# Loading ScalarE's function tables by hand in a two-layer hybrid transformer kernel

## The chip, the cores and the metric

The kernel runs on one core of one Trainium2 chip. The metric is the device time of one launch in microseconds (us). A core has five engines that run side by side and wait for one another with semaphores: TensorE (PE, with its weight loads as PEld), VectorE (DVE), ScalarE (ACT), GpSimd (POOL) and SyncE (SP, which here only issues DMAs). ScalarE evaluates functions such as Exp, Ln, Silu and Tanh from a table set that has to be loaded first, by an instruction of its own (ACT_TABLE_LOAD). One set is active at a time.

## The reference

Two layers over 256 context tokens and 256 latent tokens of width 1024. In each layer a normed and modulated input is projected to three branches, whose gated outputs are merged; a mixture of 16 experts follows.

```python
def rms_norm(x, g):
    y = xf * lax.rsqrt(jnp.mean(xf * xf, axis=-1, keepdims=True) + EPS)
...
# GLA branch: gates by log_sigmoid, chunk scan with exp(b), exp(-b) of running sums
return (jax.nn.log_sigmoid(logits) / GLA_GATE_TEMP).reshape(*hs, GLA_DK)
...
# SSD branch
xbc = jax.nn.silu(dwconv_centred(p['ssd_xbc'], lp['ssd_conv_w'], lp['ssd_conv_b']))
dt = jax.nn.softplus(raw.astype(F32) + lp['ssd_dt_bias'][d].astype(F32))
yz = y * jax.nn.silu(z)
...
# attention
p = jnp.exp(s - m)
...
gates = jax.nn.sigmoid((p['merge'] + lp['gate_b'].reshape(-1)).astype(F32))
```

The two comment lines with a branch's name stand for longer code. The router takes a sigmoid of 16 logits per token and picks two experts; an expert is a gated MLP with Silu.

## The kernel before

All work is float32, and each engine's program is written out by hand: five functions (`pe_layer`, `dve_layer`, `act_layer`, `pool_layer` and SP's stream) issue their instructions in the order in which they run, and semaphores tie them together. Nothing reorders them. A layer goes through these stages:

- **Norm 1.** For each of four tiles of 128 tokens, `act_norm` on ScalarE takes the sum of squares (Square), then `rms` takes Ln and Exp for the reciprocal root. VectorE scales the rows (L1629, `dve_scale_rows`), TensorE transposes them (L880), VectorE modulates them (L1636), and the projections start (L869, `pe_group`). In layer 1 VectorE first combines the previous layer's expert outputs (L2139 to L2142), tile by tile.
- **Projection groups.** `pe_group` fills one of two PSUM banks with 16 or 32 matmuls; ScalarE or VectorE empties it and frees it. The stream of groups (xbc, dt, qk, v, z, merge gates) is laid between the steps of the branches, to keep TensorE busy while the others work.
- **SSD.** Convolution with Silu (L1619), softplus of dt (L1377 to L1379: Abs, Exp, Ln), then the scan with Exp (L1463).
- **GLA.** Softplus of the gates (L1377 to L1379 again, 128x2048), then a loop over four chunks t. In each, TensorE runs `running(t+1)` (L1003, running sums) and one or two z groups (L869; two a step in layer 0, one in layer 1; in the last step merge gates take their place). Meanwhile VectorE turns the sums into b (L1836 to L1845, signals `b_done`), ScalarE takes exp(b) and exp(-b) (L1479, L1480), VectorE makes q and k from them (L1850, L1851), TensorE transposes k (L1020), ScalarE copies the transposes out (L1487), and TensorE multiplies them into the state (L1027). ScalarE's `act_z` (L1393, Silu of the z groups) or `act_gates` (L1407, Tanh) stands in its order between L1480 and L1487. After the loop come two small exponentials (L1489, L1490, which wait for `btm_ready`), a run of VectorE work that ends in L1895, and then TensorE's L1059.
- **Attention**, with one Exp a head (L1526), the branch norms in its middle, and merge gates (Tanh).
- **Merge and norm 2.** Output projection, residual (L1970), `act_norm` again, transposes (L880), router logits (L887), the logits' Exp (L1564), routing on VectorE, a scatter and a gather of token rows by POOL, and the experts (L1210, L1235), whose weights SP streams. Expert 0's last weights are asked for when the first gather has landed.

Of the kernel before, what the change touches and what calls it, by code (L numbers as in the profile page):

```python
# [237 lines left out]
def build(nc, I, out):  # L238
    loads, groups, find = plan()
    with ExitStack() as ctx:  # L240
# [223 lines left out]
                self.eng.wait_ge(self.sem, self.n)  # L464

        alink = None

        def tiles_of(l):
            return plan_layer(l)[0]
# [892 lines left out]
        def act_norm(act, l, which, n, t):  # L1362

            if n:
                act.wait_ge(s(f"ss{which}", l), count(f"ss{which}", l, n))
            act.activation(junk, xb[:, t, :], ACT.Square, accum_out=sumsq[:, t:t + 1]).then_inc(s(f"ss{which}", l), 1)
            act.wait_ge(s(f"ss{which}", l), count(f"ss{which}", l, n + 1))
            rms(act, sumsq[:, t:t + 1], rstd[:, t:t + 1], D).then_inc(s(f"rs{which}", l), 1)

        def rms(act, src, dst, n):  # L1370

            alink(act.activation(dst, src, ACT.Ln, scale=1.0 / n, bias=eps_t[:, 0:1]))
            return act.activation(dst, dst, ACT.Exp, scale=-0.5)

        def softplus_of_minus_abs(act, ap, src):

            alink(act.activation(ap, src, ACT.Abs))  # L1377
            alink(act.activation(ap, ap, ACT.Exp, scale=-1.0))
            return act.activation(ap, ap, ACT.Ln, bias=1.0)  # L1379
# [7 lines left out]
        def act_z(act, l, step):  # L1387
            for n, index in z_groups(l, step) if step < TT else []:
                act.wait_ge(stream_full, filled(l, "z", index))
                if n >= 2:  # L1390

                    act.wait_ge(s("yz_ready", l), count("yz_ready", l, n - 1))
                act.activation(zs[n % 2], ps[:, bank_of(l, "z", index), :], ACT.Silu).then_inc(free["act"], 1)  # L1393

        def act_r(act, l, t):

            act.wait_ge(stream_full, filled(l, "r", t))
            act.activation(kv[:, t].rearrange("p a b c -> p (a b c)"), ps[:, bank_of(l, "r", t), :], ACT.Silu)\
                .then_inc(free["act"], 1)

        def act_gate(act, l, index):

            act.wait_ge(stream_full, filled(l, "gate", index))
            a, b = span_of(l)
            dst = gate_home(l, *index)
            n = index[0] * KO + index[1]
            act.activation(dst, shaped(ps[:, bank_of(l, "gate", index), 0:b - a], dst), ACT.Tanh, scale=0.5,  # L1407
                           bias=Cl("gate_b")[:, n:n + 1]).then_inc(free["act"], 1)

# [4 lines left out]
        def act_layer(act, l):  # L1414
# [2 lines left out]
            t0 = tiles[0]  # L1417
            if l == 0:
                act.wait_ge(cond_in, 16)
                act.activation(cond[:], cond[:], ACT.Silu).then_inc(cond_ready, 1)  # L1420
                act.wait_ge(s("x_in", 0), count("x_in", 0, 16 * TT))
                act.wait_ge(s("eps_set", 0), count("eps_set", 0, 1))
            else:
                act.wait_ge(s("x_final", l - 1), count("x_final", l - 1, 1))
            for t in range(TT):
                if l and t:
                    act.wait_ge(s("x_final", l - 1), count("x_final", l - 1, t + 1))
                act_norm(act, l, 1, t, t)
            act.wait_ge(s("small_in", l), count("small_in", l, 48))
            alink(act.activation(neg_a[:], Rw("a_log"), ACT.Exp))  # L1430

            if l:
# [14 lines left out]
            for i in range(4):  # L1447
                a, b = span_of(l) if for_outputs("qk", i) else (0, TOK)
                act_group(act, l, "qk", i, qkT[:, i, a:b], scale=0.125 if i < 2 else 1.0)
            act.wait_ge(s("cum_ready", l), count("cum_ready", l, 1))  # L1450
            alink(act.activation(ecs[:], cums[:], ACT.Exp))
            act.wait_ge(s("wd_pre", l), count("wd_pre", l, 1))
            act.activation(wd[:], wd[:], ACT.Exp).then_inc(s("ecs_ready", l), 1)
# [6 lines left out]
            ins.then_inc(free["act"], 1)  # L1460
            for kq in range(8 * n_t):
                act.wait_ge(s("dm_ready", l), count("dm_ready", l, kq + 1))
                act.activation(dd[kq % 3], dd[kq % 3], ACT.Exp).then_inc(s("e_ready", l), 1)  # L1463
                for kind, t in fills(l, kq):
                    place = {"v": gv, "attq": att[:, :, 0:512]}[kind]
                    act_group(act, l, kind, t, place[:, t, :])
# [9 lines left out]
            act_z(act, l, 0)  # L1476
            for t in range(TT):
                act.wait_ge(s("b_done", l), count("b_done", l, t + 1))
                act.activation(eb[:, 0], eb[:, 0], ACT.Exp)  # L1479
                act.activation(eb[:, 1], eb[:, 1], ACT.Exp, scale=-1.0).then_inc(s("eb_ready", l), 1)  # L1480
                act_z(act, l, t + 1)
                if t == TT - 1:
                    act_gates(act, l, "last")
                act.wait_ge(s("kdt_full", l), count("kdt_full", l, t + 1))
                if t:
                    act.wait_ge(s("kv_full", l), count("kv_full", l, t))
                act.activation(kdT.rearrange("p a b -> p (a b)"), ps[:, 2, :], ACT.Copy).then_inc(s("kdt_ready", l), 1)  # L1487
            act.wait_ge(s("btm_ready", l), count("btm_ready", l, 1))
            act.activation(btm[:], btm[:], ACT.Exp)  # L1489
            act.activation(bme[:], bmt[:], ACT.Exp).then_inc(s("bme_ready", l), 1)  # L1490
            act_gates(act, l, "kv")
# [29 lines left out]
            def p_exp(n, t):  # L1521
                w = CTX if t < 2 else TOK
                act.wait_ge(s("nmax_ready", l), count("nmax_ready", l, n + 1))
                if n >= 2:
                    act.wait_ge(s("pt_full", l), count("pt_full", l, n - 1))
                act.activation(pb[n % 2][:, 0:w], ps[:, 4 + n % 2, 0:w], ACT.Exp, scale=0.125,  # L1526
                               bias=nmax[:, n:n + 1], accum_out=rsum[:, n:n + 1]).then_inc(s("p_exp", l), 1)

# [20 lines left out]
            for index, part in halves(l, len(seq) + 1):  # L1549
                if part:  # L1550
                    act_gate(act, l, index)
            act.wait_ge(s("sink_pre", l), count("sink_pre", l, 1))
            act.activation(nmax[:, 0:8 * n_t], nmax[:, 0:8 * n_t], ACT.Exp).then_inc(s("sink_exp", l), 1)
            act.wait_ge(s("o_full", l), count("o_full", l, 8 * n_t))
            act_gates(act, l, "end")
# [4 lines left out]
            for n, t in enumerate(tiles):  # L1560
                act.wait_ge(s("x_tile", l), count("x_tile", l, n + 1))
                act_norm(act, l, 2, n, t)
            act.wait_ge(s("logit_full", l), count("logit_full", l, 1))
            act.activation(sc[:, t0:, :], view(ps[:, 6, t0 * NE:TT * NE], n_t, NE), ACT.Exp, scale=-1.0)\  # L1564
                .then_inc(s("logit_exp", l), 1)
            act.wait_ge(s("hT2", l), count("hT2", l, n_t))
# [16 lines left out]

            def expert(i):
                act.wait_ge(s("up_full", l), count("up_full", l, i * 4 + 4))
                act.activation(silu_h, ps[:, 2:2 + NG32, 0:256], ACT.Silu).then_inc(s("silu_ready", l), 1)  # L1586
                if not first(i):
                    results(i - 1)
# [26 lines left out]
        def act_conv_silu(act, l, i):  # L1615
            act.wait_ge(s("conv_acc", l), count("conv_acc", l, i + 1))
            a, b = span_of(l) if for_outputs("xbc", i) else (0, TOK)
            acc = (xsT[:, i % 2, :] if i < 8 else bcT[:, i - 8, :])[:, a:b]
            act.activation(acc, acc, ACT.Silu).then_inc(s("conv_done", l), 1)  # L1619

        def act_conv_rows(act, l, i):
# [629 lines left out]
```

## Time and profile before

| | |
|---|---|
| median of 3 runs | 2886.24 us (2885.74 to 2888.28) |
| the profiled execution's own time | 2888.91 us |
| its span in the trace | 2887.1 us |
| mean TensorE clock granted | 0.949 of full speed |

All times in the trace are microseconds from the span's start. Layer 0 runs up to about 1668 us and layer 1 from there on. The experts take some 600 us and 500 us of these.

### The profile page before, as it was taken

What the parts mean: (1) busy time and instruction counts of PE and PEld (TensorE: products, weight loads), DVE (VectorE), ACT (ScalarE), POOL (GpSimd) and SP (SyncE); (2) the same over time, 40 slices, a digit from 0 to 9 for tenths busy, and PEclk for the clock granted to TensorE, in tenths of its full rate; (3) what the DMA queues carried; (4) which work ended last, traced back from release to release, by engine and by line L of the source; (5) the groups of instructions that cost most, each with busy time, mean ns of one, the idle gap of its engine ahead of it and who ended that gap; (6) DMA issues with size and microseconds to landing.
All of it is one profiled execution on the core that took longest, in us unless ns stands there. A gap on an engine that the chain in (4) does not pass through costs nothing.

```text
span 2887.1 us, 59275 instructions
## 1 busy us (share of the span) xinstructions
PE 2623.5 (91%) x27098; PEld 1600.0 (55%) x27098; DVE 692.4 (24%) x1420; ACT 454.8 (16%) x782; POOL 199.6 (7%) x189
## 2 busy tenths in 40 slices
PE   5998889999999969999999839988999599999995
PEld 2466654555544636666666515655778356666663
DVE  3425465211131410000000045355313300000001
ACT  2211122242100200000000022214330100000000
POOL 2002010021000020000000010110020100000000
PEclk9988999999999889999999969999999699999998
DMA  9440011111182379999999731221214299999994
GB/s 344 148 163 30 30 59 58 57 34 42 45 316 107 150 287 413 413 407 392 400 407 400 279 150 61 73 88 59 88 44 161 93 387 414 413 407 398 401 399 161
DMA packets 143217, 633.54 MB, mean 219 GB/s; under 512 B 13696, under 2 KB 28832, under 8 KB 108288
## 3 DMA queue, kind: packets, MB, share of 16 engines
q1 hardware_dynamic: 114832, 575.17, 51.1%
q0 software_dynamic: 13040, 43.36, 4.2%
q10 hardware_dynamic: 15232, 13.38, 1.4%
q8 instruction: 86, 1.41, 0.2%
q14 instruction: 27, 0.22, 0.0%
HBM read 605.00 MB, written 26.86 MB: 219 GB/s over the span
## 4 chain that ended last, share of the span: by engine, by line
PE 81%; DVE 6%; DMA 5%; issue 5%; ACT 1%; POOL 1%; SPq 0%; ACTq 0%; POOLq 0%; DVEq 0%
PE ps L869 33%; PE ps L1210 22%; PE ps L1235 11%; DMA arena<-in_w 2%; PE ps L1092 1%; PE ps L930 1%; PE ps L916 1%; PE ps L1194 1%; PE ps L1116 1%; DMA ring<-in_w_mod 1%; PE ps L1059 1%; PE ps L1223 1%; DVE hT L1636 1%; DMA ring<-in_w_br_c 1%; DMA arena<-y_scratch,slot_idx 1%
## 5 line engine op out<-in xcount | busy, mean ns | idle before, releaser
L1210 PE MATMUL ps<-arena,hT 128*32 128x256 f32 x13056 | 718.2, 382 | 6.4 <-DMA arena<-in_w 4.0
L1210 PEld LDWEIGHTS ps<-arena,hT 128*32 128x32 f32 x13056 | 420.1, 111 | 293.0 <-issue 7.1
L869 PE MATMUL ps<-hT,ring 128*128 128x512 f32 (+1 forms) x1280 | 475.3, 524 | 9.7 <-DVE hT L1636 6.4
L869 PEld LDWEIGHTS ps<-hT,ring 128*128 128x128 f32 x1280 | 242.2, 192 | 203.7 <-issue 184.0
L869 PE MATMUL ps<-ring,hT 128*128 128x512 f32 (+2 forms) x768 | 284.6, 529 | 1.7 <-DVE arena L1983 1.7
L2107 DVE TENSOR_TENSOR hT<-ps,arena 128x768 f32<-128x768 f32 x34 | 32.6, 959 | 1048.9 <-ACT arena L1586 1048.9
L869 PEld LDWEIGHTS ps<-ring,hT 128*128 128x128 f32 x768 | 145.8, 211 | 124.3 <-issue 120.7
L1235 PE MATMUL ps<-arena,hT 128*32 128x256 f32 x3264 | 186.9, 386 | 8.3 <-issue 4.4
L1235 PE MATMUL ps<-xb,hT 128*32 128x256 f32 x3264 | 182.3, 379 | 0.0
L869 PE MATMUL ps<-arena,ring 128*128 128x512 f32 (+1 forms) x512 | 168.4, 490 | 3.7 <-DMA ring<-in_w_br_c 2.0
L1235 PEld LDWEIGHTS ps<-arena,hT 128*32 128x32 f32 x3264 | 104.0, 111 | 78.2 <-issue 12.5
L1235 PEld LDWEIGHTS ps<-xb,hT 128*32 128x32 f32 x3264 | 106.0, 110 | 70.1
L869 PEld LDWEIGHTS ps<-arena,ring 128*128 128x128 f32 x512 | 97.4, 191 | 71.6 <-issue 60.6
L1586 ACT ACTIVATE arena<-ps 128x768 f32<-128x768 f32 x34 | 27.6, 811 | 590.0 <-PE ps L1210 590.0
L778 POOL DMA_INDIRECT hT<-h_scratch,tok_idx x36 | 32.8, 911 | 1047.0 <-PE ps L1194 984.7
L1914 DVE TENSOR_REDUCE small<-ps 128x1 f32<-128x512 f32 (+1 forms) x48 | 28.9, 602 | 255.2 <-PE ps L1095 174.7
L829 PE MATMUL ps<-ring,cond 128*2 128x128 f32 x1536 | 55.4, 311 | 34.1 <-DMA ring<-in_w_mod 29.6
L869 PE MATMUL ps<-ring,arena 128*128 128x512 f32 x192 | 83.3, 593 | 3.1 <-issue 1.8
L1576 ACT ACTIVATE arena<-ps 128x768 f32<-128x768 f32 x34 | 27.6, 812 | 370.3 <-PE ps L1235 370.3
L1385 ACT ACTIVATE arena<-ps 128x512 f32<-128x512 f32 (+1 forms) x54 | 29.7, 550 | 335.3 <-PE ps L869 335.3
L880 PE MATMUL ps<-consts,arena 128*128 128x128 f32 x112 | 22.1, 365 | 63.5 <-DVE arena L1629 49.6
L1194 PE MATMUL ps<-consts,hT 96*128 96x96 f32 x288 | 41.5, 289 | 36.2 <-DMA hT<-h_scratch,tok_idx 36.2
(290 smaller groups left out, 2203.1 us busy)
## 6 DMA issues: line engine op xcount, KB each, us to landing
arena<-in_w SPq DMA_DIRECT2D x170, 2048.0 KB, 10.4
xb<-in_w SPq DMA_DIRECT2D x34, 2048.0 KB, 10.8
ring<-in_w_in SPq DMA_DIRECT2D x30, 2048.0 KB, 8.1
ring<-in_w_mod SPq DMA_DIRECT2D x24, 2048.0 KB, 11.3
y_scratch<-arena ACTq DMA_DIRECT2D x136, 96.0 KB, 7.7
ring<-in_w_br_c SPq DMA_DIRECT2D x4, 2048.0 KB, 11.8
ring<-in_w_out SPq DMA_DIRECT2D x4, 2048.0 KB, 15.5
ring<-in_w_br_a SPq DMA_DIRECT2D x4, 1024.0 KB, 5.1
```

The lines of the kernel that those rows point to most:

```text
L778: pool.indirect_dma_start(xg[0:CAP, :], None, h_dram, bass.IndirectOffsetOnAxis(ap=idx, axis=0))\
L829: ins = pe.matmul(ps[q, g["bank"], 0:P], cond[:, k, :], w[:, k, j * P:(j + 1) * P], start=(k == 0), stop=(k == KO - 1))
L869: ins = pe.matmul(dst, left(k), right(k), start=(k == 0), stop=(k == ks - 1))
L916: ins = pe.matmul(ps[:, SPREAD[kq % 3], i * P:(i + 1) * P], da[:, t, h:h + 1].to_broadcast([P, P]), tri[d], start=True, stop=True)
L930: ins = pe.matmul(ps[:, 5 + h // 8, (h % 8) * SP:(h % 8 + 1) * SP], mm[kq % 2][:, i * P:(i + 1) * P], xw[q % 2][d][:, h * SP:(h + 1) * SP] ...
L1059: ins = pe.matmul(dst, a, b, start=(n == 0), stop=(n == len(terms) - 1))
L1194: ins = pe.transpose(ps[:, k // 4, (k % 4) * CAP:(k % 4 + 1) * CAP], xg[0:CAP, k::KO], ident[0:CAP, 0:CAP])
L1210: ins = pe.matmul(ps[32 * q:32 * q + 32, 2 + g, m * 256:(m + 1) * 256], xT[:, k, g * 32:(g + 1) * 32], ex_slot[slot][:, kk, q * 256:(q + 1 ...
L1235: ins = pe.matmul(ps[32 * q:32 * q + 32, 5 + g // 2, (g % 2) * 256:(g % 2 + 1) * 256], hidT[:, g * 2 + odd, q_in * 32:(q_in + 1) * 32], ex ...
L1385: act.activation(dst, ps[:, bank, 0:w], ACT.Copy, scale=scale).then_inc(free["act"], 1)
L1914: link(dve.tensor_reduce(nmax[:, n:n + 1], ps[:, 4 + n % 2, 0:w], AX.X, ALU.max))
L2107: dve.tensor_tensor(hid, ps[:, 2:2 + NG32, 256:512], silu_h, ALU.mult).then_inc(s("hid_ready", l), 1)
```

## The change

```diff
+        TABLES = {"exp": "exp_and_others", "log": "natural_log_exp_and_others", "silu": "silu_and_others"}
+        in_table = [""]
+
+        def table(act, *serving):
+
+            if in_table[0] not in serving:
+                act.preload_act_table_set(TABLES[serving[0]])
+                in_table[0] = serving[0]
...
             if n:
                 act.wait_ge(s(f"ss{which}", l), count(f"ss{which}", l, n))
+            table(act, "log")
             act.activation(junk, xb[:, t, :], ACT.Square, accum_out=sumsq[:, t:t + 1]).then_inc(s(f"ss{which}", l), 1)
...
         def rms(act, src, dst, n):
 
+            table(act, "log")
             alink(act.activation(dst, src, ACT.Ln, scale=1.0 / n, bias=eps_t[:, 0:1]))
...
         def softplus_of_minus_abs(act, ap, src):
 
+            table(act, "log")
             alink(act.activation(ap, src, ACT.Abs))
...
                     act.wait_ge(s("yz_ready", l), count("yz_ready", l, n - 1))
+                table(act, "silu")
                 act.activation(zs[n % 2], ps[:, bank_of(l, "z", index), :], ACT.Silu).then_inc(free["act"], 1)
...
             n = index[0] * KO + index[1]
+            table(act, "silu", "exp")
             act.activation(dst, shaped(ps[:, bank_of(l, "gate", index), 0:b - a], dst), ACT.Tanh, scale=0.5,
...
                 act.wait_ge(s("b_done", l), count("b_done", l, t + 1))
+                table(act, "log", "exp")
                 act.activation(eb[:, 0], eb[:, 0], ACT.Exp)
...
             act.wait_ge(s("btm_ready", l), count("btm_ready", l, 1))
+            table(act, "log", "exp")
             act.activation(btm[:], btm[:], ACT.Exp)
...
                     act.wait_ge(s("pt_full", l), count("pt_full", l, n - 1))
+                table(act, "exp")
                 act.activation(pb[n % 2][:, 0:w], ps[:, 4 + n % 2, 0:w], ACT.Exp, scale=0.125,
```

The same call also stands ahead of the other Exp instructions (with "log", "exp"; the sink's with "exp") and of the Silu in the convolution, in the r groups, in the experts and for the condition vector. ScalarE's program has 75 table loads before and 40 after. Lines move by the added ones (L1366 becomes L1375, L1479 becomes L1498), and every hand-written load has the line of the helper, L473.

The program order shows what the diff alone doesn't. Here is ScalarE at the first two tiles of norm 1 in layer 1, before. `ss` says that the sum of squares is there, `x_final` that VectorE has combined a tile.

```order
L1366 ACTIVATE arena,sumsq<-xb 128x1024 [waits x_final]
L1372 ACT_TABLE_LOAD
L1372 ACTIVATE rstd<-sumsq,eps_t 128x1 [waits ss]
L1373 ACT_TABLE_LOAD
L1373 ACTIVATE rstd<-rstd 128x1 [waits chain_act]
```

The same place in the changed kernel:

```order
L473 ACT_TABLE_LOAD [waits x_final]
L1375 ACTIVATE arena,sumsq<-xb 128x1024
L1382 ACTIVATE rstd<-sumsq,eps_t 128x1 [waits ss]
L1383 ACTIVATE rstd<-rstd 128x1 [waits chain_act]
L1375 ACTIVATE arena,sumsq<-xb 128x1024 [waits ss,x_final]
```

Two loads a tile, between the Square and the Exp, have become one load for the stage, and that one now stands behind the wait for the first tile.

ScalarE in step t=0 of the GLA loop in layer 1, before, up to the Exp of step t=1. `b_done` comes from VectorE, `stream_full` says that a projection group is done, `kdt_full` that TensorE has transposed k.

```order
L1479 ACT_TABLE_LOAD
L1479 ACTIVATE arena<-arena 128x512 [waits b_done]
L1480 ACTIVATE arena<-arena 128x512
L1393 ACT_TABLE_LOAD
L1393 ACTIVATE arena<-ps 128x512 [waits stream_full]
L1487 ACTIVATE arena<-ps 128x512 [waits kdt_full]
```

The same step in the changed kernel:

```order
L473 ACT_TABLE_LOAD [waits b_done]
L1498 ACTIVATE arena<-arena 128x512
L1499 ACTIVATE arena<-arena 128x512
L473 ACT_TABLE_LOAD [waits stream_full]
L1405 ACTIVATE arena<-ps 128x512
L1506 ACTIVATE arena<-ps 128x512 [waits kdt_full]
```

The number of loads is the same. The wait has moved from the ACTIVATE to the load ahead of it, so that the load begins when the wait ends and no longer before it.

ScalarE at the end of that loop in layer 1 (step t=3 and the two small exponentials), before:

```order
L1479 ACT_TABLE_LOAD
L1479 ACTIVATE arena<-arena 128x512 [waits b_done]
L1480 ACTIVATE arena<-arena 128x512
L1407 ACTIVATE xb<-ps,cols 128x256 [waits stream_full] x2
L1487 ACTIVATE arena<-ps 128x512 [waits kv_full,kdt_full]
L1489 ACTIVATE small<-small 128x16 [waits dve_step]
L1490 ACTIVATE small<-small 128x32
```

And after:

```order
L473 ACT_TABLE_LOAD [waits b_done]
L1498 ACTIVATE arena<-arena 128x512
L1499 ACTIVATE arena<-arena 128x512
L473 ACT_TABLE_LOAD [waits stream_full]
L1421 ACTIVATE xb<-ps,cols 128x256
L1421 ACTIVATE xb<-ps,cols 128x256 [waits stream_full]
L1506 ACTIVATE arena<-ps 128x512 [waits kv_full,kdt_full]
L473 ACT_TABLE_LOAD [waits dve_step]
L1509 ACTIVATE small<-small 128x16
L1510 ACTIVATE small<-small 128x32
```

## Rows read from the trace of the kernel before

**Rows 1.** The page's first lines: span; busy time by engine.

```profile
span 2887.1 us, 59275 instructions
PE 2623.5 (91%) x27098; PEld 1600.0 (55%) x27098; DVE 692.4 (24%) x1420; ACT 454.8 (16%) x782; POOL 199.6 (7%) x189
```

**Rows 2.** ScalarE's groups by line: busy us, mean ns, idle before.

```profile
L1373 ACT ACT_TABLE_LOAD x22 | 28.2, 1283 | 0.4
L1372 ACT ACT_TABLE_LOAD x20 | 25.7, 1283 | 0.3
L1479 ACT ACT_TABLE_LOAD x8 | 10.3, 1283 | 0.1
```

**Rows 3.** Timeline, norm 1 of layer 1, last tile: start, us, engine, line [idle].

```profile
1702.44 0.29 ACT L1372 ACTIVATE rstd<-sumsq,eps_t 128x1 f32<-128x1 f32 x1
1702.75 1.28 ACT L1373 ACT_TABLE_LOAD   x1
1704.05 0.20 ACT L1373 ACTIVATE rstd<-rstd 128x1 f32<-128x1 f32 x1
...
1704.28 0.75 DVE L1629 TENSOR_SCALAR arena<-xb,rstd 128x1024 f32<-128x1024 f32 x1 [3.67 <-ACT rstd L1373]
...
1715.45 22.43 PE L869 MATMUL ps<-hT,ring 128*128 128x512 f32 x48 [3.29 <-DVE hT L1636]
```

**Rows 4.** Timeline, norm 2 of layer 0 (last tile), then of layer 1.

```profile
984.13 0.75 DVE L1629 TENSOR_SCALAR arena<-xb,rstd 128x1024 f32<-128x1024 f32 x1 [4.34 <-ACT rstd L1373]
...
984.94 1.97 PE L880 MATMUL ps<-consts,arena 128*128 128x128 f32 x8 [4.04 <-DVE arena L1629]
987.50 7.01 PE L887 MATMUL ps<-router_w,hT 128*128 128x16 f32 x32 [0.58 <-DVE hT L1636]
...
2267.43 1.97 PE L880 MATMUL ps<-consts,arena 128*128 128x128 f32 x8 [5.73 <-DVE arena L1629]
```

**Rows 5.** Timeline, softplus of the GLA gates in layer 1.

```profile
1967.90 2.29 DVE L1826 SCALAR_TENSOR_TENSOR xb<-xb 128x2048 f32<-128x2048 f32 x1 [2.55 <-ACT xb L1379]
...
1971.51 3.53 PE L1003 MATMUL ps<-consts,xb 128*128 128x128 f32 x16 [4.86 <-DVE xb L1827]
```

**Rows 6.** Timeline, GLA loop of layer 1, step t=1.

```profile
1991.28 1.28 ACT L1393 ACT_TABLE_LOAD   x1
...
1992.67 0.60 PE L1020 MATMUL ps<-consts,arena 128*128 128x128 f32 x4
1992.87 0.60 ACT L1393 ACTIVATE arena<-ps 128x512 f32<-128x512 f32 x1 [0.31 <-PE ps L869]
1993.36 0.59 ACT L1487 ACTIVATE arena<-ps 128x512 f32<-128x512 f32 x1
...
1994.01 1.99 PE L1027 MATMUL ps<-arena 128*128 128x256 f32 x8 [0.74 <-ACT arena L1487]
```

**Rows 7.** Timeline, GLA loop of layer 0, step t=1.

```profile
454.26 0.42 DVE L1851 TENSOR_TENSOR arena<-arena 128x256 f32<-128x256 f32 x1
...
460.36 0.60 PE L1020 MATMUL ps<-consts,arena 128*128 128x128 f32 x4
```

**Rows 8.** Timeline, step t=3 of the loop, layer 0, then layer 1.

```profile
490.32 0.66 PE L1020 MATMUL ps<-consts,arena 128*128 128x128 f32 x4 [1.97 <-DVE arena L1851]
...
2015.88 0.66 PE L1020 MATMUL ps<-consts,arena 128*128 128x128 f32 x4 [1.94 <-DVE arena L1851]
```

**Rows 9.** Timeline, behind the small exponentials, layer 0, then layer 1.

```profile
507.84 1.42 DVE L1895 TENSOR_TENSOR arena<-ps,consts 128x256 f32<-128x256 f32 x4
...
509.41 4.27 PE L1059 MATMUL ps<-arena 128*128 128x128 f32 x24
...
2033.40 1.42 DVE L1895 TENSOR_TENSOR arena<-ps,consts 128x256 f32<-128x256 f32 x4
...
2035.05 5.09 PE L1059 MATMUL ps<-arena 128*128 128x128 f32 x32
```

**Rows 10.** Stretches: us, busy by engine, PEclk (granted clock), DMA share, GB/s.

```profile
981.00:985.00 4.00, 0.06 (x1) 0.06 (x1) 0.87 (x2) 3.06 (x4) 0.39 (x1) 0.97 1.02 347
...
2264.00:2266.00 2.00, 0.00 (x0) 0.00 (x0) 0.00 (x0) 1.97 (x3) 0.00 (x0) 0.69 0.84 336
...
1966.60:1971.20 4.60, 0.04 (x1) 0.00 (x0) 3.27 (x2) 4.54 (x6) 0.00 (x0) 1.00 0.00 0
1971.20:1975.00 3.80, 3.50 (x17) 3.50 (x18) 0.52 (x2) 3.73 (x5) 0.00 (x0) 0.55 0.00 0
```

More of the change, by code:

```diff
@@ L1397, in act_r @@
             act.wait_ge(stream_full, filled(l, "r", t))
+            table(act, "silu")
             act.activation(kv[:, t].rearrange("p a b c -> p (a b c)"), ps[:, bank_of(l, "r", t), :], ACT.Silu)\
@@ L1419, in act_layer @@
                 act.wait_ge(cond_in, 16)
+                table(act, "silu")
                 act.activation(cond[:], cond[:], ACT.Silu).then_inc(cond_ready, 1)
@@ L1462, in act_layer @@
                 act.wait_ge(s("dm_ready", l), count("dm_ready", l, kq + 1))
+                table(act, "log", "exp")
                 act.activation(dd[kq % 3], dd[kq % 3], ACT.Exp).then_inc(s("e_ready", l), 1)
@@ L1478, in act_layer @@
                 act.wait_ge(s("b_done", l), count("b_done", l, t + 1))
+                table(act, "log", "exp")
                 act.activation(eb[:, 0], eb[:, 0], ACT.Exp)
@@ L1488, in act_layer @@
             act.wait_ge(s("btm_ready", l), count("btm_ready", l, 1))
+            table(act, "log", "exp")
             act.activation(btm[:], btm[:], ACT.Exp)
@@ L1552, in act_layer @@
             act.wait_ge(s("sink_pre", l), count("sink_pre", l, 1))
+            table(act, "exp")
             act.activation(nmax[:, 0:8 * n_t], nmax[:, 0:8 * n_t], ACT.Exp).then_inc(s("sink_exp", l), 1)
@@ L1563, in act_layer @@
             act.wait_ge(s("logit_full", l), count("logit_full", l, 1))
+            table(act, "log", "exp")
             act.activation(sc[:, t0:, :], view(ps[:, 6, t0 * NE:TT * NE], n_t, NE), ACT.Exp, scale=-1.0)\
@@ L1585, in expert @@
                 act.wait_ge(s("up_full", l), count("up_full", l, i * 4 + 4))
+                table(act, "silu")
                 act.activation(silu_h, ps[:, 2:2 + NG32, 0:256], ACT.Silu).then_inc(s("silu_ready", l), 1)
@@ L1618, in act_conv_silu @@
             acc = (xsT[:, i % 2, :] if i < 8 else bcT[:, i - 8, :])[:, a:b]
+            table(act, "silu")
             act.activation(acc, acc, ACT.Silu).then_inc(s("conv_done", l), 1)
```

## The prediction

> **What bounds the kernel now.** I read the page's busy times first. TensorE is busy for 2623.5 of 2887.1 us and ScalarE for 454.8 [rows 1]. So a table load matters only where TensorE stands still for it. The groups by line give the price of a load: 1283 ns, whatever line it serves [rows 2]. In the timeline an Ln starts at 1702.44 and lasts 0.29, the load behind it runs from 1702.75 for 1.28, and the Exp begins at 1704.05 [rows 3]. A load therefore takes 1.30 us from the end of one instruction to the start of the next. The 35 loads that go, from 75 to 40, are 45 us of ScalarE's time. The question is which of them TensorE waits for, and I went through the timeline for that, stage by stage, looking for the idle times of PE and for what ended them.
>
> **What the change takes away.** Three norms end on TensorE's path.
> - Norm 1 of layer 1: VectorE has nothing else to do and waits 3.67 us for the last tile's Exp. TensorE's projections, at 1715.45, follow from it [rows 3]. Two loads stand between Square and Exp of that tile. Both go: 2 x 1.30 = 2.6. The single load that remains stands ahead of the first tile, which has time.
> - Norm 2 of each layer: VectorE waits 4.34 us for the same chain of ScalarE, and TensorE's transposes wait 4.04 us in layer 0 and 5.73 us in layer 1 [rows 4]. Logits, routing, scatter, gather and the first expert's last weights follow one from the other. So 2.6 in each layer.
> - Norm 1 of layer 0 gives nothing: VectorE scales the rows only after the modulation vector is there, and that hangs on the weights' DMA. The first load, for the condition vector's Silu, now follows its DMA; TensorE waits there for weights in any case.
> - The softplus of the GLA gates: in layer 1 VectorE waits 2.55 us for its end and TensorE 4.86 us for VectorE's [rows 5]. The load between its Exp and its Ln goes: 1.3. In layer 0 TensorE has two z groups to run in that time, and they outlast the softplus: 0. The four loads of the two `rms` calls behind it stand in ScalarE's slack in both layers.
> - The dt softplus, the scan's first Exp and the branch norms in attention: TensorE has projection or gate groups under all of them. I take 0.2 for the one short wait that I saw at the branch norms of layer 1.
>
> Sum taken away from the path: 3 x 2.6 + 1.3 + 0.2 = 9.3 us.
>
> **What the change adds.** No load is longer than before, but each now waits for what its ACTIVATE waited for.
> - GLA loop of layer 1, steps t=0, 1, 2. The load for the Silu runs from 1991.28 now, before the z group ends. The group's end releases the Silu at 1992.87, the copy L1487 follows at 1993.36, and TensorE's L1027 waits 0.74 us for it [rows 6]. With the load behind the wait, Silu, copy and L1027 all come 1.30 later. Queued behind the Silu on ScalarE is exactly that copy, and TensorE has nothing else to run. The load for exp(b) is also late by 1.30, but it delays TensorE's L1020 by less than the Silu delays the copy (in t=1 L1020 would start near 1993.4, the copy could start near 1994.0, and the Silu holds it until 1994.7). Of the two delays the larger counts: 1.3 a step, 3.9 in all.
> - The same steps in layer 0: k is ready when L1851 ends at 454.68, and TensorE comes to L1020 at 460.36 [rows 7]. Its slack of 5.7 us covers the load, and with two z groups a step the Silu's load is done while the second group runs: 0. Without a second group it would be the 1.3 of layer 1.
> - Step t=3 of both layers: TensorE already waits 1.97 and 1.94 us for exp(b) and what VectorE makes of it [rows 8]. The load comes on top: 2 x 1.3 = 2.6. The new load for the Tanh runs while VectorE and TensorE prepare the copy's input, and ends about as that does.
> - The small exponentials: VectorE's run of work behind them ends at 509.26 and at 2034.82, and L1059 starts at 509.41 and 2035.05 [rows 9]. The slack is at most 0.15 and 0.23, so the new load costs 1.1 to 1.3 in each layer; I take 1.2 and 1.1, together 2.3.
> - In attention and at the experts the loads stood behind the same wait before. Where the logarithm set is loaded for the branch norms, two or three loads take the place of four.
>
> Sum added: 3.9 + 2.6 + 2.3 = 8.8 us. The balance is -0.5 us.
>
> **A rule against the trace.** The rows say 1.30 us for a switch [rows 2, 3]. The Trainium skill (ScalarE: Activation LUTs, What ACT_TABLE_LOAD costs) says that a drain of about 1.38 us comes on top of the 1283 ns, 2.66 us for every switch. By that figure the balance of gains and losses would still be near zero, but the waits of step t=3 would come to 4.6 us. What that would do is among the rivals.
>
> **TensorE's clock.** A gap that changes its length can change what follows it. After norm 2 of layer 0 the granted clock was still 0.97 over the 4 us of the gap and half afterwards; in layer 1 it fell inside the gap, 0.69 over 2264 to 2266; in the GLA gap of layer 1 it was full until 1971.2 and about half behind that [rows 10]. The two levels are 2.4 and 1.2 GHz. After the gaps of 1.97 and 1.94 us the transposes took 0.66, near the 0.60 in step 1 [rows 6, 8].
> - The GLA gap shrinks from 4.86 to 3.6 us and would end at 1970.2, before the moment of the fall. L1003 (16 matmuls) then takes about 2.0, by the 1.99 of an L1027 of 8 larger ones as a bound, and not 3.53 [rows 5, 6]: 1.5 us gained. I count on this one.
> - The gap at norm 2 of layer 0 shrinks to 1.4 us. L887 might keep the full clock; its second half waits for VectorE anyway, so of 7.01 us at most 2.6 go [rows 4]. In layer 1 the gap is still 3.1, and the same is less likely. These I don't count: L887 has narrow matmuls, and they follow further waits.
> - The gaps of step t=3 grow from 1.97 and 1.94 to 3.3 us. A fall there would cost 1.6 us by what L1003 lost, up to 3.4 if a projection group behind it also ran slow (estimate: twice that loss and a little more). I don't count it.
>
> The sum is -0.5 - 1.5 = -2.0 us. Against the profiled execution, 2888.9 us, that is 2886.9. The runs' median lies 2.67 lower, so I forecast 2884.2 us. About 0.2% (5.8 us) is what a measurement of this kernel can tell from no change.
>
> **The rivals.**
> - A, the forecast: gains and losses of loads cancel, one gap keeps its clock. 2884.2, with 2880.5 to 2888 as its own range. Chance 0.50.
> - B, the clock also holds at norm 2: 2.6 us more in one layer or in both, 2881.6 to 2879.0, and the routing's own small matmuls may add to it. For it: the gap of 1.4 is shorter than any after which I saw a fall. Against it: the half clock lasts long there, through stretches in which TensorE has little to do. Chance 0.20; a little over half of it lies beyond -0.2%.
> - C, the slower side: in step t=3 of the GLA loop the wait of 3.3 us lets the clock fall. In one layer, at 1.6 to 3.4: 2886 to 2888; in both, and without the gain at L1003: -0.5 + 6.8, 2892.5, which is slower by over 0.2%. It decides from there on, that is, if a gap of 3.3 us is enough in both layers. For it: in layer 1's norm 2 the clock fell about 3 us into the gap. Against it: in the GLA gap it held for 4.6 us [rows 10]. Chance 0.22, of which 0.06 is beyond.
> - D, the norms' gain ends at another wait (a weights' DMA or POOL's copies ahead of the experts): then 5.2 of the gains are missing, 2889.4, and with norm 1's also 2892. Against it: each of the idle times in rows 3 and 4 is ended by ScalarE or by VectorE directly behind it. Chance 0.05.
> - E, a switch has a further cost that shows only when it stands on the path, as the rule above has it. Then the step-3 gaps reach 4.6 us and the clock falls in both: +3.2 to +6.8 on the balance, 2889 to 2893. The load in rows 3 stands on the path and shows no such cost. Chance 0.03.
> - That the change does not do what it says can be left out: the program holds 40 loads for 75.
>
> **Range and chances.** From B's far end (2879.0, less 1 for the routing) to C in one and a half layers: 2878 to 2891. Faster by over 0.2%: 0.12 of B and 0.04 of A, 0.16. Slower by over 0.2%: 0.06 of C and 0.04 of D and E, 0.10. Within: 0.74.
>
> **What the next profile would show.** 40 ACT_TABLE_LOAD of 1283 ns. Norms: no load between Square and Exp, VectorE's wait for the last tile 1.1 us in place of 3.67, and 1.7 in place of 4.34. GLA in layer 1: the wait of L1003 near 3.6, that of each L1027 in steps 0 to 2 near 2.0 in place of 0.74. L1020 in step 3 waits 3.2 to 3.3 in both layers. L1059 waits about 1.1. The granted clock behind these gaps decides between A, B and C. I am wrong if the waits of L1027 don't grow (then the kernel is faster by some 4 us more), if TensorE's waits at the norms don't shrink, or if the clock goes another way.

## Result and the profile after

The changed kernel takes 2898.4 us (median of 6 executions, 2894.1 to 2901.4), the kernel before beside it 2887.1 (6, 2885.7 to 2894.5). The ratio is 1.0029, with a 95% interval of 1.0019 to 1.0040: slower by 0.3%, which is 8 us by the ratio and 11.3 by the medians. I forecast 2884.2 with a range to 2891, so the prediction was wrong, in its sign too. The profiled execution took 2900.43 us.

The change does on ScalarE what it says. The page's first lines and the group of the loads (count, busy us, mean ns, idle time before them and what ended it):

```profile
span 2898.6 us, 59240 instructions
PE 2632.7 (91%) x27098; PEld 1601.9 (55%) x27098; DVE 692.0 (24%) x1420; ACT 410.4 (14%) x747; POOL 199.5 (7%) x189
```

```profile
L473 ACT ACT_TABLE_LOAD x40 | 51.3, 1283 | 479.1 <-DVE xb L1995 224.5 <-PE ps L1218 102.0 <-DVE arena L1870 55.2
```

ScalarE has 44.4 us less to do and 40 loads of 1283 ns are left [rows 1, 2]. The two spans differ by 11.5 us. TensorE is busy for 9.2 us more with the same 27098 matmuls and idle for 2.3 us more: the waits gained and the waits lost nearly cancel, and the rest of the loss is matmuls that ran slower. I then set the matmuls of the two traces side by side, number by number, and looked where the distance between them grows or shrinks. The lines have moved: L837, L888, L895, L1011, L1028, L1035 and L1067 are L829, L880, L887, L1003, L1020, L1027 and L1059 of the kernel before. In the experiments they can lie some lines higher.

**The first place is the start.** At 57 us the changed kernel is already 6.5 us behind. These are TensorE's first matmuls, of the kernel before and then of the changed one (start us, us, engine, line, operation, idle before and what ended it). The second row of each is the group that uses the last of the four loads of modulation weights; the third comes behind the modulation vector.

```profile
31.86 3.59 PE L829 MATMUL ps<-ring,cond 128*2 128x128 f32 x64 [1.79 <-DMA ring<-in_w_mod]
37.77 1.93 PE L829 MATMUL ps<-ring,cond 128*2 128x128 f32 x64 [2.33 <-DMA ring<-in_w_mod]
41.11 0.41 PE L1275 MATMUL ps<-consts,arena 2*128 2x2 f32 x16 [1.40 <-DVE arena L1983]
```

```profile
31.57 2.85 PE L837 MATMUL ps<-ring,cond 128*2 128x128 f32 x64 [2.10 <-DMA ring<-in_w_mod]
42.66 3.56 PE L837 MATMUL ps<-ring,cond 128*2 128x128 f32 x64 [8.24 <-DMA ring<-in_w_mod]
47.64 0.41 PE L1283 MATMUL ps<-consts,arena 2*128 2x2 f32 x16 [1.41 <-DVE arena L2008]
```

TensorE waits 8.24 us in place of 2.33 for the same 2 MB. The reason stands in GpSimd's timeline, again before and after:

```profile
34.26 0.95 POOL L686 MEMSET arena<- 128x1024 f32 x1 [24.92 <-ACT arena L1366]
35.50 5.03 POOL L690 DMA_DIRECT2D y_scratch<-arena  x10 [0.29 <-POOL arena L686]
```

```profile
27.47 0.95 POOL L694 MEMSET arena<- 128x1024 f32 x1 [18.16 <-ACT arena L1375]
28.71 5.02 POOL L698 DMA_DIRECT2D y_scratch<-arena  x10 [0.29 <-POOL arena L694]
```

GpSimd zeroes the expert output scratch through `junk`, and waits for ScalarE's last Square of norm 1, which writes that tile. Without the loads that Square ends 6.8 us earlier. So ten writes of 384 KB go out from 28.7 on, while the last of the four modulation loads is still in flight. SyncE had issued all four by 22.3 us, before the zeroing in either kernel:

```profile
1.19 21.08 SPq L561 DMA_DIRECT2D ring<-in_w_mod  x4
```

What changes is the sharing. These are the DMA queues between 33 and 37 us (packets, MB, share of the 16 engines), of the kernel before and then of the changed one. q1 carries SyncE's loads and q0 GpSimd's writes:

```profile
q1 hardware_dynamic: 770, 1.55, 105.1%
```

```profile
q0 software_dynamic: 290, 1.06, 64.7%
q1 hardware_dynamic: 298, 0.61, 39.1%
```

The engines are full in either case, but the weights get 0.61 MB in these 4 us where they had 1.55. Before, the writes were issued from 35.5 on, when that load had nearly landed.

**The norms gain what was forecast.** No load stands between their Squares and Exps any more. Timeline of the changed kernel: norm 2 of layer 0; norm 1 of layer 1; norm 2 of layer 1; and, between these two, VectorE's wait in the softplus of the gates and TensorE's behind it:

```profile
995.89 0.75 DVE L1654 TENSOR_SCALAR arena<-xb,rstd 128x1024 f32<-128x1024 f32 x1 [1.78 <-ACT rstd L1383]
...
996.70 1.09 PE L888 MATMUL ps<-consts,arena 128*128 128x128 f32 x8 [1.47 <-DVE arena L1654]
...
1711.55 0.75 DVE L1654 TENSOR_SCALAR arena<-xb,rstd 128x1024 f32<-128x1024 f32 x1 [1.11 <-ACT rstd L1383]
...
1973.56 2.29 DVE L1851 SCALAR_TENSOR_TENSOR xb<-xb 128x2048 f32<-128x2048 f32 x1 [1.27 <-ACT xb L1390]
...
1977.16 3.04 PE L1011 MATMUL ps<-consts,xb 128*128 128x128 f32 x16 [1.95 <-DVE xb L1852]
...
2279.53 1.97 PE L888 MATMUL ps<-consts,arena 128*128 128x128 f32 x8 [3.17 <-DVE arena L1654]
```

Against rows 3, 4 and 5 VectorE waits 1.11 for 3.67, 1.78 for 4.34 and 1.27 for 2.55; TensorE waits 1.47 for 4.04 and 3.17 for 5.73.

**The GLA loop loses what was forecast, and the clock with it.** The changed kernel's TensorE: layer 0 from step t=3, then layer 1 from t=0.

```profile
501.68 0.66 PE L1028 MATMUL ps<-consts,arena 128*128 128x128 f32 x4 [3.25 <-DVE arena L1876]
503.02 3.40 PE L1035 MATMUL ps<-arena 128*128 128x256 f32 x8 [0.69 <-ACT arena L1506]
...
523.44 4.27 PE L1067 MATMUL ps<-arena 128*128 128x128 f32 x24 [0.82 <-DVE arena L1920]
...
1990.20 1.99 PE L1035 MATMUL ps<-arena 128*128 128x256 f32 x8 [2.02 <-ACT arena L1506]
...
2000.51 0.66 PE L1028 MATMUL ps<-consts,arena 128*128 128x128 f32 x4 [0.56 <-DVE arena L1876]
2002.41 1.99 PE L1035 MATMUL ps<-arena 128*128 128x256 f32 x8 [1.25 <-ACT arena L1506]
...
2013.39 0.66 PE L1028 MATMUL ps<-consts,arena 128*128 128x128 f32 x4 [1.23 <-DVE arena L1876]
2014.74 3.02 PE L1035 MATMUL ps<-arena 128*128 128x256 f32 x8 [0.69 <-ACT arena L1506]
2017.55 7.78 PE L877 MATMUL ps<-hT,ring 128*128 128x256 f32 x32
2027.87 0.66 PE L1028 MATMUL ps<-consts,arena 128*128 128x128 f32 x4 [2.55 <-DVE arena L1876]
2029.21 3.66 PE L1035 MATMUL ps<-arena 128*128 128x256 f32 x8 [0.69 <-ACT arena L1506]
...
2049.90 5.16 PE L1067 MATMUL ps<-arena 128*128 128x128 f32 x32 [1.03 <-DVE arena L1920]
```

In steps 0 to 2 the waits of L1028 and L1035 together are 2.02, 1.81 and 1.92, where L1027 alone waited 0.74 [rows 6]. The eight matmuls L1035 take 1.99 us at 2.4 GHz; three times they take 3.0 to 3.7, behind the waits of step t=3 in both layers and behind the 1.23 us of step t=2 in layer 1. The table by stretches shows why (us; busy time by engine; then the granted clock, DMA share, GB/s):

```profile
504.00:507.50 3.50, 3.50 (x9) 2.31 (x8) 1.02 (x3) 0.00 (x0) 0.00 (x0) 0.59 0.00 0
2011.60:2015.60 4.00, 2.08 (x10) 1.21 (x9) 2.12 (x5) 2.75 (x4) 0.00 (x0) 0.99 0.57 160
2015.60:2019.00 3.40, 3.40 (x10) 2.69 (x9) 1.18 (x3) 0.00 (x0) 0.00 (x0) 0.50 1.05 404
2025.30:2029.30 4.00, 0.77 (x6) 0.51 (x5) 1.43 (x4) 3.77 (x6) 0.00 (x0) 0.99 0.00 0
2029.30:2032.70 3.40, 3.40 (x8) 2.76 (x9) 0.00 (x0) 0.00 (x0) 0.00 (x0) 0.51 0.00 0
```

The clock holds in the stretch with the wait (0.99) and is at or near 1.2 GHz in the one behind it (0.50 to 0.59), in which TensorE is busy throughout. This makes 5.1 us: 1.4, 1.0 and 1.7 for the three slow L1035, 0.7 for the group behind the second (L877, 7.78 us for 7.07 before) and 0.3 for the group behind the first (7.36 for 7.03).

**The end of layer 0's scan loses 3.4 us, for which the forecast had no term.** No wait changed there; the same matmuls ran longer. In the changed kernel:

```profile
411.17 3.65 PE L973 MATMUL ps<-arena 128*128 128x512 f32 x4 [1.93 <-DVE arena L1775]
416.32 5.41 PE L995 MATMUL ps<-gate_w,arena 16*128 16x256 f32 x16 [1.50 <-issue]
```

In the kernel before the two took 1.96 and 3.85.

### The profile page after: what moved, and what is told of

Same layout as the page of the kernel before. It is cut to its first block, busy times and chain, and to the rows that moved or that the text cites. A ratio compares the mean times of both kernels' runs of the same rounds, so it can differ in the third digit from the quotient of the medians.

```text
span 2898.6 us, 59240 instructions
## 1 busy us (share of the span) xinstructions
PE 2632.7 (91%) x27098; PEld 1601.9 (55%) x27098; DVE 692.0 (24%) x1420; ACT 410.4 (14%) x747; POOL 199.5 (7%) x189
## 4 chain that ended last, share of the span: by engine, by line
PE 81%; DVE 7%; issue 5%; DMA 4%; ACT 1%; POOL 1%; SPq 0%; ACTq 0%; POOLq 0%; DVEq 0%
PE ps L877 32%; PE ps L1218 23%; PE ps L1243 11%; PE ps L1100 1%; PE ps L938 1%; PE ps L924 1%; PE ps L1202 1%; DMA ring<-in_w_mod 1%; PE ps L1124 1%; PE ps L1067 1%; PE ps L1231 1%; DVE hT L1661 1%; DMA ring<-in_w_br_c 1%; DMA arena<-in_w 1%; DMA arena<-y_scratch,slot_idx 1%
## 5 line engine op out<-in xcount | busy, mean ns | idle before, releaser
L877 PE MATMUL ps<-hT,ring 128*128 128x512 f32 (+1 forms) x1280 | 477.6, 526 | 9.5 <-DVE hT L1661 6.1
L877 PEld LDWEIGHTS ps<-hT,ring 128*128 128x128 f32 x1280 | 243.6, 193 | 205.4 <-issue 185.3
L877 PE MATMUL ps<-ring,hT 128*128 128x512 f32 (+2 forms) x768 | 285.9, 531 | 1.7 <-DVE arena L2008 1.7
L877 PEld LDWEIGHTS ps<-ring,hT 128*128 128x128 f32 x768 | 145.3, 209 | 126.2 <-issue 122.6
L877 PE MATMUL ps<-arena,ring 128*128 128x512 f32 (+1 forms) x512 | 168.4, 490 | 5.1 <-DMA ring<-in_w_br_c 3.5
L877 PEld LDWEIGHTS ps<-arena,ring 128*128 128x128 f32 x512 | 97.4, 191 | 73.0 <-issue 60.6
L473 ACT ACT_TABLE_LOAD x40 | 51.3, 1283 | 479.1 <-DVE xb L1995 224.5
L837 PE MATMUL ps<-ring,cond 128*2 128x128 f32 x1536 | 54.8, 309 | 40.3 <-DMA ring<-in_w_mod 35.9
L877 PE MATMUL ps<-ring,arena 128*128 128x512 f32 x192 | 83.3, 593 | 3.1 <-issue 1.8
## 6 DMA issues: line engine op xcount, KB each, us to landing
ring<-in_w_mod SPq DMA_DIRECT2D x24, 2048.0 KB, 11.3
```

The costliest lines, as they stand in the source:

```text
L473: act.preload_act_table_set(TABLES[serving[0]])
L837: ins = pe.matmul(ps[q, g["bank"], 0:P], cond[:, k, :], w[:, k, j * P:(j + 1) * P], start=(k == 0), stop=(k == KO - 1))
L877: ins = pe.matmul(dst, left(k), right(k), start=(k == 0), stop=(k == ks - 1))
```

## The experiments

The ten ran in three groups (e1 to e4, e5 to e8, e9 and e10). The kernel before took 2887.9, 2890.3 and 2889.0 us beside them, so across groups the ratios are what can be compared. Each ratio is that of a kernel to the kernel before, with its 95% interval. Theory 1: the earlier zeroing costs the 6 us at the start. Theory 2: loads behind waits cost the GLA loop its time, and the clock comes on top.

**e1, e2: the zeroing alone.** e1 is the changed kernel, with

```diff
                 pool.wait_ge(s("ss1", 0), count("ss1", 0, TT))
+                pool.wait_ge(freer(0, "mod", 2), freed(0, "mod", 2))
                 pool.memset(junk, 0.0).then_inc(s("zeroed", 0), 1)
```

> The changed kernel, with one wait added on POOL: it clears the buffer and zeroes the spare rows of y_scratch (ten DMAs of 384 KB) only when the third modulation group has been taken out of PSUM, about 35 us into the run, as late as in the kernel before. Theory 1 (the faster norm 1 of layer 0 sets off the zeroing 6.8 us earlier, where it competes with the fourth modulation weights; 4.9 us of wait and 1.6 us of slow clock behind it): the fourth group starts near 37.7 again in place of 42.7, and the kernel is 5 to 6.5 us faster than the changed one, about 2891 to 2893 against 2898. Rival (the late weights are chance, or come from the late Silu of the condition vector): no difference to the changed kernel beyond 1.5 us, and the fourth group stays near 42.

e2 is the kernel before, with the early zeroing and nothing else of the change:

```diff
-                pool.wait_ge(s("ss1", 0), count("ss1", 0, TT))
-                pool.memset(junk, 0.0).then_inc(s("zeroed", 0), 1)
+                pool.wait_ge(s("ss1", 0), count("ss1", 0, 2))
+                pool.memset(ys[:, 0, :], 0.0).then_inc(s("zeroed", 0), 1)
...
-                    pool.dma_start(y_dram[b:b + CAP, :], junk[0:CAP]).then_inc(s("y_zero", 0), 16)
+                    pool.dma_start(y_dram[b:b + CAP, :], ys[0:CAP, 0, :]).then_inc(s("y_zero", 0), 16)
```

> The kernel before with its automatic table loads; only POOL's zeroing takes its zeros from another buffer (the ys region) and waits for two sums of squares in place of four, so that it starts near 27 us, when it does in the changed kernel. Theory 1: this alone costs the kernel before 5 to 6.5 us, about 2892 to 2894, with the fourth modulation group at 42 to 43. Rival: within 1.5 us of before.

Measured: e1 2893.7 us, ratio 1.0019 (1.0010 to 1.0028); e2 2898.2, ratio 1.0034 (1.0022 to 1.0047). The last modulation group in e1, then in e2:

```profile
37.82 3.59 PE L838 MATMUL ps<-ring,cond 128*2 128x128 f32 x64 [1.84 <-DMA ring<-in_w_mod]
```

```profile
45.42 3.59 PE L829 MATMUL ps<-ring,cond 128*2 128x128 f32 x64 [10.15 <-DMA ring<-in_w_mod]
```

The zeroing alone makes the old kernel as slow as the whole change does (10 us where I expected 5 to 6.5; the group is 7.7 late, for the zeroing starts still earlier, at 27.2). Delaying it brings the group back to 37.8, though the condition vector's Silu is as late in e1 as in the changed kernel, so that isn't the cause. By the times e1 gave less than the 5 to 6.5, 4.7 us by the medians and 2.9 by the ratios, and the intervals of e1 and of the changed kernel overlap; in the trace the last group ran at the low clock (3.59 us for 1.93), which leaves 4.8 us of the 6.5. The sign is the same, and e4 against e3, in one group, gives 5.9 by the medians and 5.2 by the ratios.

**e3, e4: the loads ahead of their waits.** In e3 the changed kernel's loads stand ahead of the waits in the GLA loop: for the z groups' Silu (below), and in the same way for the gates' Tanh, for exp(b) (`b_done`) and for the small exponentials (`btm_ready`). e4 is e3 with the wait of e1.

```diff
+                table(act, "silu")
                 act.wait_ge(stream_full, filled(l, "z", index))
                 if n >= 2:
 
                     act.wait_ge(s("yz_ready", l), count("yz_ready", l, n - 1))
-                table(act, "silu")
```

> The changed kernel with the same 40 loads, but in the z groups, the merge gates, the Exp of the GLA loop and the small exponentials the load stands ahead of the wait and no longer behind it. Theory 2 (the loads behind the waits cost 8.8 us by the sum, and their longer gaps let the clock fall in step 3 and about it, 3 to 6 us more): 9 to 14 us faster than the changed kernel, about 2885 to 2889; L1027's waits (there L1035) are back at 0.7 in layer 1, and the transposes in step t=3 wait 2.0. Rival (ScalarE's loads don't matter there and only the clock's chance does): under 4 us.

> Both edits at once: the late zeroing and the loads ahead of their waits. If the two causes are separate and add, 14 to 20 us faster than the changed kernel and 5 to 10 us faster than the kernel before, about 2878 to 2882. If they are not separate, or if the gains at the norms (3 x 2.6) don't reach the end, it is within 3 us of the kernel before.

Measured: e3 2889.1 us, ratio 1.0004 (0.9995 to 1.0013); e4 2883.2, ratio 0.9986 (0.9977 to 0.9995). Without a load saved or added, the places alone are worth 9.3 us (changed kernel to e3; 7.2 by the ratios) and 10.5 us (e1 to e4; 9.5 by the ratios). I had expected 9 to 14 for the first. e4 is 4 to 5 us faster than the kernel before and 12 to 15 faster than the changed one, at or a little under the low ends of what I expected (5 and 14): the two causes are separate and add. In e4 the rows of the loop read as in the kernel before, but for one fall of the clock that the kernel before did not have:

```profile
1977.98 1.99 PE L1036 MATMUL ps<-arena 128*128 128x256 f32 x8 [0.74 <-ACT arena L1507]
...
2010.79 0.66 PE L1029 MATMUL ps<-consts,arena 128*128 128x128 f32 x4 [1.94 <-DVE arena L1877]
2012.13 3.78 PE L1036 MATMUL ps<-arena 128*128 128x256 f32 x8 [0.69 <-ACT arena L1507]
```

So the clock can also fall behind the old gap of 1.94 us. Over all twelve traces, before, after and the ten runs, step t=3 of the two layers has 24 such gaps. Where the load for exp(b) is behind its wait (changed kernel, e1, e6) the gap is 2.5 to 3.3 us, and L1035 was slow behind all six. Where it is 1.9 to 2.0 us, L1035 was slow behind 6 of 18, five of them in layer 1 (e4, e5, e7, e8, e10) and one in layer 0 (e5).

**e5: the norms' loads put back into e4.** `again` holds for norm 2 of both layers and norm 1 of layer 1.

```diff
...
+            if again:
+                act.preload_act_table_set(TABLES["log"])
             alink(act.activation(dst, src, ACT.Ln, scale=1.0 / n, bias=eps_t[:, 0:1]))
+            if again:
+                act.preload_act_table_set(TABLES["log"])
             return act.activation(dst, dst, ACT.Exp, scale=-0.5)
```

> The kernel of e4 (zeroing delayed, loads of the GLA loop ahead of their waits), with a load of the logarithm set written again ahead of the Ln and ahead of the Exp of each tile in norm 2 of both layers and norm 1 of layer 1, as they stood in the kernel before. Theory 1 (each of these three norms ends on TensorE's path, and two loads stand there): +2.6 at each, 7.8 us in all, against 2883.2 of e4 2891.0, and TensorE's matmuls behind each norm come 2.6 later one after the other. Rival (the gain of the norms is given back later, at a DMA or a collision): the steps show, but the end is later by less than 3 us, 2883 to 2886.

Measured: 2891.8 us, ratio 1.0004 (0.9995 to 1.0014). Against e4 TensorE falls back by 2.6 us at each of the three norms, 7.7 in all, and VectorE waits 4.34 us again as in rows 4:

```profile
2270.61 1.28 ACT L1387 ACT_TABLE_LOAD   x1
2271.90 0.20 ACT L1388 ACTIVATE rstd<-rstd 128x1 f32<-128x1 f32 x1
2272.14 0.75 DVE L1659 TENSOR_SCALAR arena<-xb,rstd 128x1024 f32<-128x1024 f32 x1 [4.34 <-ACT rstd L1388]
```

By the times the loss is 5.2 us against e4's ratio and 9.5 against that of its repetition e10, on both sides of the 7.8. The closest comparison is with e8 below, which ran beside e5 and also has a late zeroing and no loads in these three norms: 7.6 us by the medians, 8.1 by the ratios. The gain is real and reaches the end.

**e6, e7: one load at a time.** Both are e1 with a part of e3: e6 only the Silu's load ahead, e7 only that for exp(b).

> The kernel of e1 (after, with the zeroing delayed) with only the z groups' Silu load moved ahead of its wait; the loads for exp(b), the gates' Tanh and the small exponentials stay behind theirs. Chained theory (the load for exp(b), still behind its wait, pushes the Silu's load, and that one then ends after the z group): in layer 1 step t=0 gets its 1.3 back (L1036 waits 0.74), steps t=1 and t=2 only about 0.3 each, t=3 and the small exponentials nothing: about 1.9 us, plus up to 1.5 of clock behind t=2; against 2893.7 of e1 2890.3 to 2891.8. Rival (each load has its price of its own, as the prediction summed it): 3.9 us, 2889.8, and L1036 waits 0.74 in each of the three steps.

> The kernel of e1 with only the load for exp(b) moved ahead of the wait on b_done. Chained theory: the waits of L1029 in t=1 and t=2 of layer 1 (0.56 and 1.23) go to 0, but L1036 waits 2.0 there, so these steps give nothing; t=3 gives 1.3 in each layer (L1029 waits 1.9 to 2.0), and with that gap back at its old length the clock that fell behind it holds in one layer or both, 1.9 to 5: 2.6 to 7 us, 2887 to 2891. Rival (the clock falls behind t=3 whatever the gap is): 2.6 us, 2891.1.

Measured: e6 2890.5 us, ratio 0.9999 (0.9990 to 1.0008); e7 2889.6, ratio 0.9998 (0.9989 to 1.0008). By ratios they are 5.8 and 6.1 us better than e1. For e7 that is in the expected range; for e6 it is more than the 1.9 to 3.4 of the chained theory and than the 3.9 of its rival. The executions of one kernel spread over some 10 us, and what is beyond the waits I can't assign. The waits themselves decide for the chained theory. Layer 1, steps t=1 and t=2, in e6 and then in e7:

```profile
1989.54 0.66 PE L1029 MATMUL ps<-consts,arena 128*128 128x128 f32 x4 [0.56 <-DVE arena L1877]
1991.14 1.99 PE L1036 MATMUL ps<-arena 128*128 128x256 f32 x8 [0.95 <-ACT arena L1507]
...
2002.12 0.66 PE L1029 MATMUL ps<-consts,arena 128*128 128x128 f32 x4 [1.23 <-DVE arena L1877]
```

```profile
1990.94 0.60 PE L1029 MATMUL ps<-consts,arena 128*128 128x128 f32 x4
1993.56 3.48 PE L1036 MATMUL ps<-arena 128*128 128x256 f32 x8 [2.02 <-ACT arena L1507]
...
2007.46 3.68 PE L1036 MATMUL ps<-arena 128*128 128x256 f32 x8 [2.02 <-ACT arena L1507]
```

With one of the two loads ahead, the other still holds the step: 1.51 of wait in t=1 in e6, 2.02 in e7, against 0.74 with both ahead. The clock fell behind the 2.02 in e7, and had not behind the 2.02 in the changed kernel.

**e8: a slower ScalarE.** e3, with the two loads of e5 put into norm 1 of layer 0 alone. GpSimd's program is that of the changed kernel.

> The kernel of e3 (after, loads of the GLA loop ahead of their waits, zeroing where it was) with the logarithm set loaded again ahead of the Ln and of the Exp of each tile in norm 1 of layer 0 alone. Nothing in GpSimd's program changes. Theory 1 (the zeroing starts when ScalarE's last Square of that norm ends, and its DMAs hold up the fourth weights' load if they start early): ScalarE's extra loads, 6 to 7.8 us of them ahead of the last Square, put the zeroing back to 34 to 35 us, the fourth group of L837 starts near 37.8 in place of 43.3, and the time is that of e4: about 2883.5, 5 to 6 us faster although ScalarE does more. Rival (the later start comes from something else, such as the placing of this run's transfers): the group stays near 43 and the time at 2889.

Measured: 2884.1 us where the kernel before takes 2890.3, ratio 0.9976 (0.9967 to 0.9985). ScalarE has eight loads more, and the kernel is 8 us faster than e3 by the ratios, 5 by the medians, where I expected 5 to 6. GpSimd's zeroing, then TensorE's last modulation group:

```profile
35.85 0.95 POOL L694 MEMSET arena<- 128x1024 f32 x1 [26.52 <-ACT arena L1375]
```

```profile
37.84 1.93 PE L837 MATMUL ps<-ring,cond 128*2 128x128 f32 x64 [1.93 <-DMA ring<-in_w_mod]
```

**e9, e10: two controls.** e9 is the kernel before with e1's wait; e10 is e4 word for word.

> The kernel before, with only the wait of e1 in GpSimd's program: the zeroing of the scratch waits for the third group of the modulation, too. Before, the zeroing ran from 34.3 us, when the fourth weights' load was nearly done. Theory 1: nothing was to be gained there, and moving the zeroing back by 2 to 4 us changes nothing: 2887 to 2889 on a chip where the kernel before takes 2888, ratio 0.999 to 1.001, and the fourth modulation group starts at 37.7. So the gain of e1 over the changed kernel is a repair and no gain of its own. Rival (the zeroing already held up that load before): the group starts 1 us or more earlier and the kernel is 1 to 3 us faster than before.

> The kernel of e4 once more, word for word, on the chip of this run, to see whether its 0.9986 against the kernel before and e8's 0.9976 are the same number. If e8's slow first norm is only another way to put the zeroing back, both are the same kernel for TensorE: ratio here 0.9975 to 0.999, and the fourth modulation group at 37.7 to 37.9. Rival (the extra loads of e8, or the later end of its zeroing, gave something more): 0.9986 again or more.

Measured: e9 2888.4 us, ratio 0.9998 (0.9989 to 1.0007), the group at 37.38: nothing was to be gained there before. e10 2881.3, ratio 0.9971 (0.9961 to 0.9981). So e4's design is faster than both kernels, than the one before by 0.14% and 0.29% in its two runs. These differ by 0.15%, 4 us, which is how far the ratios of one kernel may lie apart from group to group; e8's 0.9976 lies between them.

e9 also has the slow end of layer 0's scan, with the scan of the kernel before:

```profile
410.84 5.49 PE L988 MATMUL ps<-gate_w,arena 16*128 16x256 f32 x16 [1.50 <-issue]
```

It costs 3.4 us there and in e2, whose scan is the same, and e1's trace doesn't have it. So the runs give no reason to put it down to the change.

## Why the prediction was wrong

**The step that failed** is "Norm 1 of layer 0 gives nothing: VectorE scales the rows only after the modulation vector is there". VectorE's side of it was right. But the Squares have a second listener: GpSimd waits for the last of them before it zeroes through their output tile. I had followed the norm's result and not its semaphore, and had taken a ScalarE that is done earlier for free. It cost 6.5 us in the trace; e1, e2 and e8 show it from three sides, and e9 that the place was harmless before. None of my rivals held it: D looked for DMAs ahead of the experts, not at the start.

It isn't the whole of the miss. e1, without it, still has 1.0019 of the time before, where the forecast was 0.9993.

**The clock** was the second error, of size. I counted 1.5 us gained at the gates' softplus. L1011 took 3.04 us for 3.53 [rows 5], a gain of 0.5, and the group behind it took 7.75 for 7.03 and lost 0.7. It is the same in e1, where the wait was as forecast (3.62): 2.98 us, and then 7.81 for 7.03. So that term should have been nothing. I left rival C uncounted, at 0.22, and the three slow L1035 with what follows them cost 5.1. One of them came behind a gap for which I had counted no fall: t=2, where the wait is 1.23. And 3.4 us went at the end of layer 0's scan. The other way, 1.6 us came back at the small matmuls of layer 0's routing, in part as rival B had it (L1175, eight matmuls: 1.25 us for 1.87).

**What held**, term by term: 1283 ns a load and 1.30 on the path, without the further cost of rival E; the norms 7.8 forecast, 7.7 by the waits and by how the matmuls shift (the last transposes of norm 2 in layer 0 kept the full clock, 1.09 us for 1.97, but L895 behind them waits for VectorE, so nothing came of it); the softplus 1.3, 1.28 in VectorE's wait; steps 0 to 2 of layer 1 3.9, and 3.5 by the waits; step 3 of layer 0 1.3, 1.28; small exponentials 2.3, 0.82 and 1.03. In step 3 of layer 1 the wait grew by 0.61 only, as the group ahead of it ran 0.7 longer at the low clock. For L1011 I had a wait of 3.6 and it was 1.95, as the group ahead of it ran 1.6 us longer (10.17 for 8.55). For L1027 I had 2.0 in each of steps 0 to 2; that is so in step 0, while in steps 1 and 2 a part of the 1.3 stands ahead of L1028 already. The choice that of the two late loads the larger counts is confirmed by e6 and e7. I did not see the 0.2 of the branch norms.

The sum as the trace has it: norms -7.7, softplus -1.3, L1011 and its group +0.2, steps 0 to 2 +3.5, step 3 +1.9, small exponentials +1.9, together -1.5, where I had -2.0. Then +6.5 of the zeroing and, of the clock, +5.1, +3.4 and -1.6 make 11.9, and the two spans differ by 11.5. The median difference is 11.3.

**Open**: how much of the clock's 5.1 us belongs to the change. e1's trace, with the same late loads, has the same three slow groups (3.55, 2.95 and 3.68 us). With the loads ahead e3 has none of them, and e4, e5, e8 and e10 have one in step 3 of layer 1 (3.78), which with the group behind it costs 3.0; e5 has one in layer 0 too. That the loads' places are worth 7 to 10 us where their waits sum to 7.3 leaves 0 to 3 for the clock. The mean granted clock over the executions is 0.945 for the changed kernel, 0.946 to 0.947 for the kernel before and for e4; single executions of a kernel differ by as much.

## What to carry to other kernels

A load of a table written by hand belongs ahead of the wait of its ACTIVATE: there it was free (e3, e4), and behind the wait it cost up to 1.3 us wherever TensorE was next. When an engine off the critical path becomes faster, list all that wait on its semaphores, the queues that issue DMAs first: what starts earlier there may take the DMA engines from a load that is waited for. Then hold it back by a wait of its own, and not by the slowness of another engine.

## What the runs showed of the hardware

More work on ScalarE made the kernel faster: eight table loads, 10 us of its time, put the zeroing back and the last modulation group came 5.5 us earlier (37.84 in e8 for 43.34 in e3). Ten writes on GpSimd's queue took 1.06 of 1.67 MB in 4 us from a load that SyncE had issued well before them, and left it 0.61 where it had 1.55. TensorE's clock fell to 1.2 GHz behind waits of 1.9 to 2.0 us in some steps (e4, e7) and not in others of the same length (the changed kernel at 1990, the kernel before at 2016); the length of a gap alone did not tell which. In step t=3 it fell behind all six gaps of 2.5 to 3.3 us and behind 6 of 18 of 1.9 to 2.0.
